# Merging projection, residual norm, modulation, router and top-k into one stage by token tile, and moving the shared expert's down product

### Which function is being tuned?

```python
x = layer_norm(ALPHA * x + mod[2] * (mix @ w_out), ln_g[l, 0], ln_b[l, 0])   # projection, residual norm
h = x * (1.0 + mod[4]) + mod[3]                                               # modulation
scores = sigmoid(h @ router_w); _, idx = lax.top_k(scores + router_bias, 6)   # router, top-k
sel = take_along_axis(scores, idx, axis=1); wts = sel / sel.sum(1) * 2.5
routed = sum_over_chosen(wts * ((silu(h @ w_gate[e]) * (h @ w_up[e])) @ w_down[e]))
shared = (silu(h @ s_gate) * (h @ s_up)) @ s_down
x = layer_norm(ALPHA * x + mod[5] * (routed + shared), ln_g[l, 1], ln_b[l, 1])
h_next = x * (1.0 + mod_next[1]) + mod_next[0]                                # only after layer 0
```

### Which lines change?

`project_out`, `residual_norm`, `modulate` and the first half of `moe`'s first block become one block, `project_norm`, whose engines go tile by tile: PE projects tile i, then transposes tile i-1 and makes the router product of tile i-2. The modulation is folded with the norm's gain and bias, so that the modulated tile is made straight from the normalized one. The inverse root is now two small operations of POOL (add, power -0.5) in place of ACT's square root and DVE's reciprocal. Loads of the first two experts' weights are issued when the last projection ends. The shared expert's gate and up products are cut into four and put between the small products of the ranking; its down product moves to the loop's block, ahead of the first expert. `combine_norm` reads rows in two transfers, sums six rows on PE and one pair on POOL, makes the next layer's modulated tiles itself, and in layer 1 stores the output by tile. Packing of the latent rows joins `project_norm` of layer 1.

```diff
+        def share_up(pe, m, n, n_tok):
+            w = expert_view(2)[n]
+            for k in range(KD):
+                mm = pe.matmul(PS[4 + 2 * m + n][:, 0:n_tok], w[:, k, P * m:P * m + P], HTt[:, k, 0:n_tok], start=(k == 0), stop=(k == KD - 1))
+            if n:
+                mm.then_inc(s_("sh_up"), 1)
...
+        def project_norm(l, cks, srcT, nt, n_tok, lhs, upto, large):
+            rank_of = ranking(large)[1]
+            pn = {n: s_("pn_" + n) for n in ("in", "proj", "freed", "var", "root", "ready", "turned", "copied")}
+            r_in, rprod, sig, picked, gates_out, hd_out = (s_(n) for n in ("r_in", "rprod", "sig", "picked", "gates_out", "hd_out"))
+            pair = lambda i: PSA[:, 1024 * (i % 2):1024 * (i % 2) + 1024]
+            TMP = cut(A, 4096, D)
+            gate, shift, scale = (MOD[:, D * n:D * n + D] for n in (2, 3, 4))
...
                     for i in range(nt):
+                        if i == nt - 1:
+                            sp.wait_ge(chunk_used, cks[1] + 1)
+                            load(sp, l, 0, 0)
+                            load(sp, l, 1, 1)
+                        sp.wait_ge(pn["ready"], i + 1)
                         sp.dma_start(hd[P * i:P * i + P, 0:D], H[:, i, :]).then_inc(hd_out, 16)
...
+                    def turn(i):
+                        pe.wait_ge(pn["ready"], i + 1)
+                        if i:
+                            pe.wait_ge(pn["copied"], 2 * i)
+                        h = H[:, i, :].rearrange("t (p k) -> t k p", k=KD)
+                        for g in range(2):
+                            for k in range(4):
+                                tr = pe.transpose(PS[4 + g][:, P * k:P * k + P], h[:, 4 * g + k, :], ident[:])
+                            tr.then_inc(pn["turned"], 1)
+                    def route(i):
+                        pe.wait_ge(r_in, 32)
+                        pe.wait_ge(pn["copied"], 2 * i + 2)
+                        if i >= 2:
+                            pe.wait_ge(sig, i - 1)
                         for k in range(KD):
+                            mm = pe.matmul(PS[6 + i % 2][:, 0:E], plain_cols(HT[:], k, i), RW[:, k, :], start=(k == 0), stop=(k == KD - 1))
                         mm.then_inc(rprod, 1)
                     for i in range(nt):
                         for n in range(2):
+                            arrived(pe, cks[n])
+                            if i >= 2:
+                                pe.wait_ge(pn["freed"], i - 1)
+                            for k in range(KD):
+                                mm = pe.matmul(PS[2 * (i % 2) + n], lhs(srcT, k, i), view(cks[n])[:, k, :], start=(k == 0), stop=(k == KD - 1))
+                            if i == nt - 1:
+                                mm.then_inc(chunk_used, 1)
+                            elif n:
+                                mm.then_inc(pn["proj"], 1)
+                            if n == 0 and i >= 2:
+                                route(i - 2)
+                        if i:
+                            turn(i - 1)
+                    route(nt - 2)
+                    turn(nt - 1)
+                    route(nt - 1)
+                    pe.wait_ge(s_("w_in2"), 48)
+                    share_up(pe, 0, 0, n_tok)
...
+                    dve.wait_ge(pn["in"], 32)
+                    DV.link(dve.tensor_scalar(scale, scale, 1.0, None, ALU.add))
+                    DV.link(dve.tensor_tensor(TMP, scale, LNB, ALU.mult))
+                    DV.then(dve.tensor_tensor(shift, shift, TMP, ALU.add))
+                    DV.link(dve.tensor_tensor(scale, scale, LNG, ALU.mult))
                     for i in range(nt):
+                        x = Xt[:, i, :]
+                        if i == nt - 1:
+                            dve.wait_ge(chunk_used, cks[1] + 1)
+                        else:
+                            dve.wait_ge(pn["proj"], i + 1)
+                        dve.tensor_tensor(TMP, pair(i), gate, ALU.mult).then_inc(pn["freed"], 1)
+                        dve.wait_ge(pn["freed"], i + 1)
+                        DV.link(dve.scalar_tensor_tensor(x, x, ALPHA, TMP, ALU.mult, ALU.add))
+                        for s in range(2):
+                            DV.then(dve.bn_stats(stats[:, 6 * s:6 * s + 6], x[:, 512 * s:512 * s + 512]))
+                        DV.settle()
+                        dve.bn_aggr(mv, stats).then_inc(pn["var"], 1)
+                        if i:
+                            finish(i - 1)
+                        dve.wait_ge(pn["root"], i + 1)
+                        DV.link(dve.tensor_scalar(x, x, mv[:, 0:1], rstd[:, 0:1], ALU.subtract, ALU.mult))
+                        DV.link(dve.tensor_tensor(H[:, i, :], x, scale, ALU.mult))
+                        dve.tensor_tensor(H[:, i, :], H[:, i, :], shift, ALU.add).then_inc(pn["ready"], 1)
+                        if i >= 2:
+                            pick(i - 2)
+                    pick(nt - 2)
+                    finish(nt - 1)
+                    pick(nt - 1)
...
+                    share_up(pe, 0, 1, n_tok)
+                    for n, (lo, hi) in enumerate(((384, 512), (256, 384), (128, 256))):
+                        pe.wait_ge(diag, n + 1)
+                        pe.matmul(PS[0][:, lo:hi], onesf[:], SC2, start=True, stop=True).then_inc(spread, 1)
+                        if n < 2:
+                            share_up(pe, 1, n, n_tok)
...
+                    load(sp, l, 3, 3)
+                    for i in range(nt):
+                        sp.wait_ge(moved, 2 * i + 2)
+                        sp.dma_start(parts[P * i:P * i + P, TOPK, :], YT[i % 2]).then_inc(yd_out[i % 2], 16)
+                    load(sp, l, 2, 2)
...
+                    wd = expert_view(2)[2]
+                    pe.wait_ge(mul, 2)
+                    for i in range(nt):
+                        for n in range(2):
+                            j = 2 * i + n
+                            if j >= 4:
+                                pe.wait_ge(moved, j - 3)
+                            for m in range(2):
+                                mm = pe.matmul(PS[(0, 1, 6, 7)[j % 4]], HB[:, m, P * i:P * i + P], wd[:, m, 512 * n:512 * n + 512], start=(m == 0), stop=(m == 1))
+                            mm.then_inc(down, 1)
                     pe.wait_ge(x_in[0], 16)
                     turn_rows(pe, 0, 0, size(0, 0)).then_inc(turned, 1)
+                    pe.wait_ge(moved, 2 * nt)
...
+                    for i in range(nt):
+                        if i >= 2:
+                            act.wait_ge(yd_out[i % 2], 16 * (i // 2))
+                        for n in range(2):
+                            j = 2 * i + n
+                            act.wait_ge(down, j + 1)
+                            act.activation(YT[i % 2][:, 512 * n:512 * n + 512], PS[(0, 1, 6, 7)[j % 4]], ACT.Copy).then_inc(moved, 1)
...
                     for i in range(nt):
+                        for r in range(6):
+                            if r == 0:
+                                pe.wait_ge(cn[f"head{i % 2}"], 16 * (i // 2) + 16)
+                                if i >= 2:
+                                    pe.wait_ge(cn["free"], i - 1)
+                            if r == 3:
+                                pe.wait_ge(cn[f"rest{i % 2}"], 16 * (i // 2) + 16)
+                            if r == 5:
+                                pe.wait_ge(cn["pair"], i + 1)
+                            for n in range(2):
+                                mm = pe.matmul(PS[4 + 2 * (i % 2) + n], ident[:], YR[i % 2][:, r, 512 * n:512 * n + 512], start=(r == 0), stop=(r == 5))
+                        mm.then_inc(cn["total"], 1)
+                        if l == 0 and i:
+                            turn(i - 1)
+                    if l == 0:
+                        turn(nt - 1)
...
+                        y = YR[i % 2][:, 0, :]
+                        dve.wait_ge(cn["total"], i + 1)
+                        DV.link(dve.tensor_tensor(y, total(i), MOD[:, 5 * D:6 * D], ALU.mult))
+                        dve.scalar_tensor_tensor(x, x, ALPHA, y, ALU.mult, ALU.add).then_inc(cn["free"], 1)
+                        dve.wait_ge(cn["free"], i + 1)
                         for s in range(2):
                             DV.then(dve.bn_stats(stats[:, 6 * s:6 * s + 6], x[:, 512 * s:512 * s + 512]))
                         DV.settle()
+                        dve.bn_aggr(mv, stats).then_inc(cn["var"], 1)
+                        if i:
+                            finish(i - 1)
+                        dve.wait_ge(cn["root"], i + 1)
+                        DV.link(dve.tensor_scalar(x, x, mv[:, 0:1], rstd[:, 0:1], ALU.subtract, ALU.mult))
+                        if l == 0:
+                            h = HB2[i % 2]
+                            if i >= 2:
+                                dve.wait_ge(cn["turned"], 2 * i - 2)
+                            DV.link(dve.tensor_tensor(h, x, scale, ALU.mult))
```

(98 more changed lines are left out.)

221 lines of the change are left out of this document (122 added, 99 removed).

### What did one profiled run look like?

How to read it: one execution, slowest core, us unless ns; L and a number is a source line. 1 busy time by engine, 2 the same in 40 slices (tenths; PEclk the granted TensorE clock), 3 DMA queues, 4 the chain that set the end, 5 groups by cost and what they waited for, 6 DMA issues and landing times. The chain is left out here.

```text
span 2398.3 us, 31276 instructions
## 1 busy us (share of the span) xinstructions
PE 1946.9 (81%) x10913; PEld 1057.7 (44%) x10914; DVE 849.8 (35%) x2010; ACT 461.6 (19%) x856; POOL 434.1 (18%) x410
## 2 busy tenths in 40 slices
PE   6986868687676999999999944975579899999982
PEld 3443434344243555454555512632435555555551
DVE  2026262625352233232333326294422222222223
ACT  1123322332010111111111101382111111111110
POOL 0003030303101122221222123020012221222222
PEclk8998989898867999999999976998689999999996
DMA  9114272424062899999999854210459999999963
GB/s 298 42 71 131 92 268 81 139 78 152 18 228 113 303 381 370 369 381 353 381 380 380 320 213 166 91 35 14 186 206 365 394 386 379 383 364 378 379 265 157
DMA packets 156731, 581.05 MB, mean 242 GB/s; under 512 B 29456, under 2 KB 55312, under 8 KB 116832
## 3 DMA queue, kind: packets, MB, share of 16 engines
q1 hardware_dynamic: 130560, 517.63, 57.1%
q0 software_dynamic: 25216, 40.17, 4.9%
q10 hardware_dynamic: 864, 22.02, 2.2%
HBM read 580.47 MB, written 51.07 MB: 263 GB/s over the span
## 5 line engine op out<-in xcount | busy, mean ns | idle before, releaser
L1223 POOL DMA_INDIRECT A<-token_rows,half x128 | 134.6, 1051 | 877.0 <-DVE half L1216 868.0
L1250 PE MATMUL PS<-W,A 128*64 128x256 f32 x2176 | 266.4, 400 | 29.5 <-DMA W<-in_exp_w_down 20.0
L1271 DVE SCALAR_TENSOR_TENSOR A<-A,PS 64x256 f32<-64x256 f32 (+1 forms) x128 | 61.6, 482 | 589.7 <-ACT A L1401 589.7
L1252 PE MATMUL PS<-W,A 128*128 128x512 f32 x448 | 214.2, 634 | 26.2 <-DMA W<-in_exp_w_down 16.9
L1267 PE MATMUL PS<-W,A 128*64 128x512 f32 (+1 forms) x768 | 233.1, 597 | 0.0
L1250 PEld LDWEIGHTS PS<-W,A 128*64 128x64 f32 x2176 | 175.5, 144 | 101.2 <-issue 27.1
L1401 ACT ACTIVATE A<-PS 64x256 f32<-64x256 f32 (+1 forms) x128 | 48.5, 379 | 711.3 <-PE PS L1250 404.1
L1238 PEld LDWEIGHTS PS<-ident,A 64*128 64x128 f32 (+1 forms) x1024 | 125.1, 198 | 110.5 <-issue 96.6
L1238 PE MATMUL PS<-ident,A 64*128 64x64 f32 (+1 forms) x1024 | 142.6, 281 | 13.8 <-DMA A<-token_rows,half 13.8
L1252 PEld LDWEIGHTS PS<-W,A 128*128 128x128 f32 x448 | 88.5, 203 | 133.5 <-issue 123.9
L1428 DVE COPY A<-PS 64x512 f32<-64x512 f32 (+1 forms) x128 | 88.7, 693 | 163.8 <-PE PS L1267 163.8
(11 more groups left out here) (290 smaller groups left out, 2512.7 us busy)
## 6 DMA issues: line engine op xcount, KB each, us to landing
W<-in_exp_w_gate SPq DMA_DIRECT2D x96, 1024.0 KB, 8.4
W<-in_exp_w_up SPq DMA_DIRECT2D x96, 1024.0 KB, 11.2
W<-in_exp_w_down SPq DMA_DIRECT2D x96, 1024.0 KB, 16.9
W<-in_ada_w SPq DMA_DIRECT2D x24, 2048.0 KB, 7.4
HT<-in_exp_w_gate SPq DMA_DIRECT2D x32, 1024.0 KB, 7.5
HT<-in_exp_w_up SPq DMA_DIRECT2D x32, 1024.0 KB, 10.3
A<-in_exp_w_down SPq DMA_DIRECT2D x32, 1024.0 KB, 15.9
A<-token_parts ACTq DMA_DIRECT2D x6, 3584.0 KB, 14.2
```

The costliest lines, as they stand in the source:

```text
L1223: return pool.indirect_dma_start(XG[o][0:sl, :], None, hd, bass.IndirectOffsetOnAxis(ap=IX[q][0:sl], axis=0), bounds_check=n_tok - 1, oob_ ...
L1250: mm = pe.matmul(PS[g][64 * n:64 * n + 64, 0:HID], x, w[:, n, k, :], start=(k == 0), stop=(k == KD - 1))
L1252: mm = pe.matmul(PS[g][0:sl, :], x, w[:, :, k, :], start=(k == 0), stop=(k == KD - 1))
L1271: weigh = lambda dve, o, g, e, sl: dve.scalar_tensor_tensor(HM[o][0:sl], SU[o][0:sl], XG[g][0:sl, bass.ds(e + D, 1)], up_of(o, sl), ALU.mu ...
```

### What were the times without the change?

| What | Value |
|---|---|
| Profiled execution | 2400.77 us |
| its span | 2398.3 us |
| PE busy | 1946.9 us (81%) |
| PE weight loads busy | 1057.7 us (44%) |
| DVE busy | 849.8 us (35%) |
| ACT busy | 461.6 us (19%) |
| POOL busy | 434.1 us (18%) |
| DMA, mean over the span | 242 GB/s |
| first projection (L408) begins | 582.6 us |
| index and expert loop's block begins, layer 0 | 756.2 us |
| index and expert loop's block begins, layer 1 | 1749.3 us |

### Did it help?

New time over old: 0.9559, so faster.

The changed kernel takes 2293.0 us (median of 4 runs, 2291.0 to 2295.5) where the kernel before takes 2398.4 us (4 runs): a ratio of 0.9559 with a 95% interval of 0.9546 to 0.9572, or 105 us less. The forecast was 2305 us, with 2283 to 2335 as the range. The profiled execution has a span of 2289.8 us against 2398.3.

The account below looks back on a forecast made before the run. Between the expert loops nothing was taken to bound the kernel for long: PE, DVE and transfers wait for one another; the loops are weight-stream bound. Terms 48 + 36 + 6 + 2 = 92 us less gave 2305 us, range 2283 to 2335.

Parts of the forecast that it names:

- the two large terms: Merged stages before the expert loops: 48 us less in layer 0 and 36 us less in layer 1.
- the second norm: After each expert loop: about 6 us less from layer 0's modulation overlapping the tiles, 2 us less at the end.
- Layer 0, forecast 48 us less: Layer 0 before its expert loop: choices end near 674 us, expert list ready near 701 instead of 756.
- the transposes and router products between projections: Layer 0 projections: some 13 us of PE work in between moves the last projection from 640 to about 652 us.
- The down product in the loop's block: Layer 0 loop start: about 14 us of product goes into the 8.0 us gather wait and costs 6 us.
- Layer 1, forecast 36 us less: Layer 1 before its loop: last projection near 1673 us, choices near 1696, list near 1713 where it was 1749.3.
- The 3 us expected of packing and block ends: Layer 1, merged projection stage: packing and block ends were to give 3 us.
- the modulation that overlaps: Second norm of layer 0: modulation overlaps the tiles, about 6 us less.
- eats most: Kernel end: PE summing six rows instead of four at low clock eats most of the gain, leaving 2 us less.
- The loops keep their pace: Both expert loops: pace unchanged, bound by the weight stream, which starts with them.
- The feared way to be slower: Later second and third expert loads stall first experts, gaps lower PE's clock: over 92 us, about 2405 us; slower given 0.015.

### Why was the prediction right, and where its terms were off?

The forecast was 92 us less, 2305 us; measured were 105 us less, 2293.0 us. The direction and the two large terms held; the second norm was sized wrong.

**The main cause of the outcome.** Between the expert loops the engines waited for one another, and three of those waits went. First, the norm and modulation of earlier tiles run on VectorE while TensorE projects later ones: with VectorE held back until the last projection the changed kernel took 2328.5 us, 35.6 us more. Second, the shared expert's products no longer stand on the chain that makes the list of experts: with this alone the kernel before took 2363.1 us, 35.7 us less. Third, the rewritten second norm: with the old one put back the changed kernel took 2309.6 us, 16.6 us more. The router's and shared weights, asked for a stage earlier, gave 13.2 us by themselves. These four make 101 of the 105 us. They were not forced to add up, as two were taken out of the changed kernel and two put into the one before; but by the intervals of their ratios each is known to 6 to 10 us only, so that the sum comes so near is in part chance. PE's busy time is the same in both kernels (1946.9 and 1945.8 us), and both loops keep their length within 1.3 us.

**Layer 0, forecast 48 us less: 54.1 measured where the first expert's result is weighed.** The mechanism was right. The last choice was forecast near 674 us and came at 669.5, the list near 701 and came at 696.0. The term that was mis-sized is the transposes and router products between projections, put at 13 us: they took 5.9 us, as from the first projection's start to the last one's end it is 63.1 us after 57.2 before. TensorE stays busy there, and the granted clock with it: eight transposes take 1.0 us and a tile's router products 1.9 us, where after a wait they take 2.0 and 3.65. At these slower rates three sets of transposes and two tiles' router products would make 13 us. The Trainium skill (TensorE: Matmul & The Clock Gate, Part 1) has the array at 1.2 GHz when idle and at 2.4 GHz under sustained work; by that rule such products halve their time, and the trace agrees: before the change the stretch from 665 to 703 us ran at a granted clock of 0.55, near the lower level, and the changed kernel's stretch from 638 to 672 us at 0.80. The down product in the loop's block was forecast to cost 6 us (14 us of product, 8.0 of it hidden) and cost 6.1, which is luck: the product took 16.5 us and lengthened the wait by 8.7, and the first expert's products, at the higher clock behind it, took 7.1 us in place of 9.9 and gave some 2.6 back.

**Layer 1, forecast 36 us less: 35.3 measured** (a lead of 66.7 us at the last pass of the recurrent unit and of 102.0 us at the first weighed expert). The mechanism was right, and the size too, by steps that partly cancel. The 3 us expected of packing and block ends did not show by the end of the projections, which came 35.8 us after the recurrent unit where it was 33.8 before. From there to the list it took 39.1 us in place of 75.1. The down product took 9.9 us; it lengthened the gather's wait by 1.5 us, and the first expert's products at the higher clock gave back more than that. In both layers a wait for the router's bias row went, 6.4 and 9.8 us, that was named in no term.

**The second norm, forecast 6 us less between the layers and 2 us at the end: 15.5 and 5.3 measured.** This is the step that failed. Between the layers the forecast counted only the modulation that overlaps. It had no term for the third tile's rows, which are asked for when VectorE has released the first tile's buffer: 30.9 us after the first request before, 23.2 after. In the kernel before (start us, duration us, what):

```profile
1406.87 0.84 ACTq L1606 DMA_DIRECT2D A<-token_parts  x2
...
1428.49 1.23 DVE L1584 TENSOR_TENSOR A<-PS,A 128x1024 f32<-128x1024 f32 x1 [37.94 <-PE PS L1559]
...
1429.75 3.15 DVE L1585 TENSOR_TENSOR A<-A,MOD 128x1024 f32<-128x1024 f32 x1
...
1432.94 3.25 DVE L1586 SCALAR_TENSOR_TENSOR X<-X,A 128x1024 f32<-128x1024 f32 x1
...
1437.80 0.33 ACTq L1606 DMA_DIRECT2D A<-token_parts  x1
```

and in the changed kernel, where the first pass starts at 1374.61 us:

```profile
1353.91 0.37 ACTq L1699 DMA_DIRECT2D A<-token_parts  x1
...
1375.87 1.22 DVE L1677 SCALAR_TENSOR_TENSOR X<-X,A 128x1024 f32<-128x1024 f32 x1
...
1377.12 0.33 ACTq L1699 DMA_DIRECT2D A<-token_parts  x1
```

Of these 7.7 us, 5.2 come from the passes up to the release: two of 1.2 us, where there were three of 1.2, 3.15 and 3.25 us, the latter two beside POOL's additions. Another 1.6 come from the request itself, which ScalarE made only after its square root and now makes right behind the release, and 0.9 from an earlier start. The rest of the 15.5 us lies behind the request: the third tile's sum begins 10.0 us after it in place of 14.5, and from there to the next layer's first product it takes 40.2 us in place of 43.6. None of these parts was run alone.

Two runs show what the new form of the norm depends on. With POOL's second addition put back, the stretch from the first request to the next layer's first product grew from 73.4 to 81.3 us and the kernel took 2301.0 us: TensorE waited 4.4 us for that sum, and one slowed pass added 1.1. With each tile's rows in one transfer again, the norm's bias row landed after 22.2 us in place of 13.2, the stretch grew to 85.7 us and the kernel took 2307.0 us.

At the end of the kernel the forecast had PE sum six rows at the low clock, after 16 matmuls in 10.2 us had been read as low, and this "eats most" of the gain. That reading was wrong: the granted clock over those 10 us was 0.68, and 0.50 only in the first 4; for the changed kernel's 48 matmuls, 22.3 us, it was 0.93. On the chain PE's part did grow by 12.1 us, as both tiles' sums lie on it now and only the first tile's 10.2 us did before. But it starts 7.9 us after the request in place of 12.7, what VectorE has left behind it takes 10.3 us in place of 21.4, and the kernel ends 3.1 us after that in place of 4.5: 5.3 us in all.

**The loops keep their pace:** right. From the first weighed expert to the second norm they took 627.8 us before and 629.0 after in layer 0, 577.3 and 576.1 in layer 1. That the weight stream is what bounds them was argued and not tested. The feared way to be slower, late loads of the experts numbered 2 and 3, did not show: the early steps of the loop are as far apart as before (8.8 and 12.4 us in both kernels).

Not settled: what each of block ends, folded modulation and the inverse root on POOL gave by itself. None was run alone, and the sum leaves them about 4 us together, less than the uncertainty of its parts.

### What carries over to other kernels?

Where stages follow one another over all tiles, look at which engine is idle in each, and at the small products that a serial chain waits for: large work on the same engine should stand between them, not ahead of them. Before calling a stage bound by transfers, ask what releases the buffer that the next request waits for: here that request came 7.7 us earlier, half of what the stage between the layers won. Small constants that a stage needs first should be asked for a stage earlier, as the router's bias row was here; for the norm's bias row, which large transfers beside it delay, this was not run.

### What did the runs show of the hardware that was not expected?

- **A small transfer on one queue lands later beside large ones on another, and cutting these helps it.** With a tile's seven rows as one transfer of 3584 KB the bias row of 512 KB on SyncE's queue landed after 22.2 us, with transfers of 1536 and 2048 KB after 13.2 us. From 1354 to 1368 us, with that row on its way, the rows' queue moved 4.47 MB in 172 packets and SyncE's 0.72 MB with one transfer, and 3.97 MB in 312 packets and 1.13 MB with the cut. Over the longer stretch the cut does not leave SyncE's queue more: from 1350 to 1400 us the rows' queue had 67.4% of the DMA engines' time with the cut and 55.2% without, at the same 365 to 369 GB/s in all, and the next layer's weights landed after 50.4 us with the cut and 33.0 without. With the cut the later tiles' rows are asked for earlier, so these shares do not show the cut alone. Whether the smaller packets are what helps, and how the engines choose between queues, was not tested.
- **POOL beside VectorE slows passes with two inputs from SBUF, not the pass from PSUM.** In the second norm before the change a pass from PSUM took 1.22 us at 1439.04 us beside a POOL addition that ran from 1439.28 to 1441.62, and the next two, from SBUF alone, 2.40 and 3.25 us. The Trainium skill (GPSIMD Engine Reference, section 1, Specifications) says that the engine's SBUF interfaces are shared with VectorE, with contention for VectorE instructions in a 2-port perf mode or with two SBUF inputs; for the two inputs the trace agrees. A MEMSET by POOL in the changed kernel (3.51 us from 1417.75) goes with a one-input pass of 3.97 us where it takes 0.81 otherwise; in which mode that pass ran, no trace shows.
